# Layer-norm sums of one pass: from the output stage of the pass to the slots of the next pass

**Profiler page.** How to read it: one execution, slowest core, us unless ns; L and a number is a source line. 1 busy time by engine, 2 the same in 40 slices (tenths; PEclk the granted TensorE clock), 3 DMA queues, 4 the chain that set the end, 5 groups by cost and what they waited for, 6 DMA issues and landing times.

```text
span 2702.5 us, 58500 instructions; the slowest of 8 cores (2692.9 to 2702.5 us)
## 1 busy us (share of the span) xinstructions
PE 2568.5 (95%) x19704; PEld 1518.8 (56%) x20056; DVE 1537.5 (57%) x4491; ACT 1144.2 (42%) x2449; POOL 384.1 (14%) x718
## 2 busy tenths in 40 slices
PE   5999999999999999999999999999999999999994
PEld 2666556555565555655555544455555555655552
DVE  2556621556565566655556566645565567655645
ACT  1444422444444444534435344544444444444434
POOL 2111111111111111111111111111111221111100
PEclk8999999999999999999999999999999999999997
DMA  9666567777566665676656878776666999966663
GB/s 168 118 116 116 88 124 117 129 126 128 93 117 112 105 108 98 112 121 104 107 97 111 138 132 132 126 123 107 108 107 102 155 168 162 154 107 106 108 123 117
DMA packets 116160, 323.57 MB, mean 120 GB/s; under 512 B 12576, under 2 KB 42016, under 8 KB 115744
## 3 DMA queue, kind: packets, MB, share of 16 engines
q0 software_dynamic: 105888, 299.35, 67.7%
q1 hardware_dynamic: 9984, 20.47, 2.4%
HBM read 610.69 MB, written 8.39 MB: 229 GB/s over the span
## 4 chain that ended last, share of the span: by engine, by line
PE 91%; issue 3%; DVE 2%; DMA 2%; ACT 1%; POOL 0%; DVEq 0%; ACTq 0%; POOLq 0%
PE psum L456 59%; PE psum L489 18%; PE psum L560 2%; PE psum L545 2%; PE psum L532 2%; PE psum L502 2%; DMA arena<-mask 2%; PE psum L466 1%; PE psum L517 1%; PE psum L570 1%; PE psum L579 1%; DVE arena L872 1%; DVE arena L876 0%; ACT arena L644 0%; DVE arena L866 0%
## 5 line engine op out<-in xcount | busy, mean ns | idle before, releaser
L456 PE MATMUL psum<-arena 128*128 128x512 bf16 (+6 forms) x10873 | 1674.8, 308 | 59.2 <-DVE arena L885 17.0
L456 PEld LDWEIGHTS psum<-arena 128*128 128x128 bf16 x11120 | 906.8, 98 | 734.5 <-issue 70.5
L489 PE MATMUL psum<-arena 128*128 128x512 bf16 (+3 forms) x3497 | 546.4, 310 | 11.8 <-DVE arena L830 4.9
L810 DVE CUSTOM_DVE_ANT_0 arena<-psum,arena 128x256 f32<-128x256 f32 x608 | 270.7, 482 | 487.7 <-PE psum L532 487.5
L489 PEld LDWEIGHTS psum<-arena 128*128 128x128 bf16 x3584 | 292.8, 98 | 227.9 <-issue 16.6
L701 ACT ACTIVATE arena<-arena 128x257 f32<-128x257 f32 x608 | 302.2, 500 | 34.5 <-DVE arena L810 29.7
L977 POOL DMA_DIRECT2D arena<-wA x272 | 145.0, 534 | 1114.8 <-PE psum L456 910.9
L633 ACT ACTIVATE arena<-psum,arena 128x640 f32<-128x640 f32 (+3 forms) x128 | 98.3, 768 | 334.3 <-PE psum L456 334.3
L962 DVE SCALAR_TENSOR_TENSOR arena<-psum,arena 128x640 f32<-128x640 f32 (+3 forms) x128 | 101.1, 790 | 233.2 <-PE psum L489 232.0
L644 ACT ACTIVATE arena<-psum 128x640 f32<-128x640 f32 (+3 forms) x128 | 86.7, 678 | 333.2 <-PE psum L456 332.9
L822 DVE TENSOR_SCALAR arena<-arena 128x256 bf16<-128x256 f32 x608 | 187.7, 351 | 61.6 <-DVE arena L817 52.6
(11 more groups left out here) (69 smaller groups left out, 2023.4 us busy)
## 6 DMA issues: line engine op xcount, KB each, us to landing
arena<-wA POOLq DMA_DIRECT2D x272, 512.0 KB, 5.3
arena<-wG POOLq DMA_DIRECT2D x128, 512.0 KB, 5.2
arena<-wO POOLq DMA_DIRECT2D x128, 512.0 KB, 5.1
arena<-wE POOLq DMA_DIRECT2D x128, 64.0 KB, 5.4
arena<-xT SPq DMA_DIRECT2D x4, 1536.0 KB, 12.8
arena<-xT SPq DMA_DIRECT2D x4, 1280.0 KB, 9.9
outT<-arena SPq DMA_DIRECT2D x16, 320.0 KB, 2.3
arena<-wP POOLq DMA_DIRECT2D x32, 128.0 KB, 5.8
```

Source lines behind the costliest of these rows:

```text
L456: mm = pe.matmul(out[:, c:d], lhsT=W[:, dc, :], rhs=xh(p, dc, a + c, a + d), start=(dc == 0), stop=(dc == DC - 1))
L489: mm = pe.matmul(out[:, a:b], lhsT=W[:, c, :], rhs=ab(p, c)[:, a:b], start=(k == 0), stop=(k == DC - 1))
L810: dve.tensor_tensor_reduce(out=SC[:, k, hd, 0:256], in0=score_bank[:, hd * 256:hd * 256 + 256], in1=pair[:, hd, :], scale=-0.125, scalar=S ...
```

**Starting point.**

| quantity | before |
|---|---|
| time, median of 3 runs (lowest to highest) | 2754.82 us (2701.8 to 3186.61) |
| time of the profiled execution | 2704.91 us |
| its span on the slowest core | 2702.5 us |
| TensorE matmul busy | 2568.5 us (95%) |
| VectorE busy | 1537.5 us (57%) |
| ScalarE busy | 1144.2 us (42%) |
| GpSimd busy | 384.1 us (14%) |
| mean granted TensorE clock of that core | 0.986 |
| chain that ended last | PE 91%, issue 3%, DVE 2%, DMA 2%, ACT 1% |

**Reference program.**

```python
def layer_norm(x, gain, bias):
    xf = x.astype(jnp.float32)
    mu = jnp.mean(xf, axis=-1, keepdims=True)
    var = jnp.mean(jnp.square(xf - mu), axis=-1, keepdims=True)
    y = (xf - mu) * lax.rsqrt(var + LN_EPS)
    return (y * gain.astype(jnp.float32) + bias.astype(jnp.float32)).astype(x.dtype)

def hybrid_layer(x, p_i, w_in, b_in, w_out, ...):
    h = jnp.einsum('bsd,dc->bsc', x, w_in) + b_in
    q, k, v, g_attn, u_pool, g_pool = jnp.split(h, SPLIT_POINTS, axis=-1)
    a = banded_sink_attention(q, k, v, sinks, bias_hqk, valid) * jax.nn.silu(g_attn)
    b = multiscale_pool(u_pool, w_pool, pool_scale) * jax.nn.silu(g_pool)
    mix = jnp.einsum('bsc,cd->bsd', jnp.concatenate([a, b], axis=-1), w_out)
    ple = jax.nn.sigmoid(jnp.einsum('bsd,de->bse', x, w_gate_ple)) * jnp.einsum('bsp,pd->bsd', p_i, w_ple)
    return layer_norm(DEEPNORM_ALPHA * x + mix + ple, ln_gain, ln_bias)

for i in range(DEPTH):
    x = hybrid_layer(x, p[i], w_in[i], b_in[i], w_out[i], ...)
```

**Modification.** In all passes but the last, the sums are no longer taken in the output stage. In slots 2 to 17 of the next pass ScalarE squares one row in each slot into bf16. With the weight loads of slots 8 to 23 GpSimd adds one row, and its squares, to two float32 sums of [128 x tokens]. In slots 25, 29 and 33 TensorE multiplies up to two blocks of each sum by a 128 x 128 matrix of ones in float32, which leaves the sum over partitions on every partition. VectorE then takes mean and reciprocal root on [128 x 256], in up to 15 operations for each of the three parts, four of them in each slot. The spread matmuls, their evictions and the diagonals go, and `normalise` starts in chunk 0 of the output stage (in chunk 2 before). The last pass keeps the old way.

```diff
+ADD_AT = 8
+NROOT = 15
...
+        for d in range(16):
+            self.slots[2 + d].square.append(d)
+            self.slots[ADD_AT + d].add.append(d)
+        for k in range(3):
+            self.slots[25 + 4 * k].part.append(k)
+            for i in range(4):
+                self.slots[25 + 4 * k + i].root += [(k, 4 * i + m) for m in range(4) if 4 * i + m < NROOT]
...
+    def sums(q, k):
+        if q is first:
+            return A.view((rxh, rab)[k] + 20480, [6, 128], F32)
+        if q is final:
+            return A.view((gt_off + 5120, rab + 20480)[k], [q.nb, 128], F32)
+        return X[:, 5 * k:5 * k + q.nb, 0:128]
+    def squares(q, d):
+        if q is first:
+            return [(0, 4, A.view(rxh + 23552, [4, 128], BF16)), (4, 6, A.view(rab + 23552, [2, 128], BF16))]
+        at = 128 * (d % 2)
+        return [(0, q.nb, A.view(x_off, [DC, KEEP * 2], BF16)[:, 10:10 + q.nb, at:at + 128])]
...
     def normed_at(d):
-        return [] if d < 2 else [2 * d - 4, 2 * d - 3] if d < 4 else [d]
+        return [0, 1] if d == 0 else [d + 1] if d < DC - 1 else []
...
+        def sum_up(q, k):
+            a, b = stat_parts(q)[k]
+            if k == 0:
+                pe.wait_ge(*row_sum[q, DC - 1, 1])
+                pe.wait_ge(*b_out[q, 7])
+            else:
+                pe.wait_ge(*root_step[q, k - 1, 1])
+            for i in range(2):
+                mm = pe.matmul(sums_bank[:, i, 0:128 * (b - a)], lhsT=ONEF, rhs=sums(q, i)[:, a:b, :], start=True, stop=True)
+            mm.then_inc(*sums_mm.up((q, k)))
...
                 if s.kind == "v":
-                    if q is not None:
-                        stats(q, DC - 1)
                     v_chunk(p)
...
             for d in range(DC):
                 out_chunk(p, d)
-                if d:
-                    stats(p, d - 1)
-                if d < 2 and q is not None:
-                    spread(q, d)
+                if p is final and d:
+                    stats(d - 1)
...
+        def square(q, d):
+            bufs = 1 if q is first else 2
+            act.wait_ge(*y_out[q, d])
+            if d >= bufs:
+                act.wait_ge(*row_sum[q, d - bufs, 1])
+            for a, b, place in squares(q, d):
+                done = act.activation(out=place, in_=blocks(xrow(q, d))[:, a:b, :], func=AF.Square)
+            done.then_inc(*row_sq.up((q, d)))
...
+            if i == 0:
+                dve.wait_ge(*sums_mm[q, k])
+                done = dve.tensor_scalar(out=mean, in0=one, scalar1=1.0 / D, scalar2=None, op0=ALU.mult)
+            else:
+                dve.wait_ge(*root_step[q, k, i - 1])
...
+                elif i % 3 == 2:
+                    done = dve.tensor_tensor(out=tmp, in0=r, in1=r, op=ALU.mult)
+                elif i % 3 == 0:
+                    done = dve.scalar_tensor_tensor(out=tmp, in0=tmp, scalar=-0.5, in1=var, op0=ALU.mult, op1=ALU.mult)
+                else:
+                    done = dve.scalar_tensor_tensor(out=var if i == 13 else r, in0=tmp, scalar=1.5, in1=r, op0=ALU.add, op1=ALU.mult)
+            done.then_inc(*root_step.up((q, k, i)))
...
+        def add_row(q, d):
+            pool.wait_ge(*y_out[q, DC - 1])
+            row = blocks(xrow(q, d))
+            if d == 0:
+                pool.tensor_copy(out=sums(q, 0), in_=row).then_inc(*row_sum.up((q, d, 0)))
+            else:
+                pool.wait_ge(*row_sum[q, d - 1, 1])
+                pool.tensor_tensor(out=sums(q, 0), in0=sums(q, 0), in1=row, op=ALU.add).then_inc(*row_sum.up((q, d, 0)))
+            pool.wait_ge(*row_sq[q, d])
+            for a, b, place in squares(q, d):
+                if d == 0:
+                    done = pool.tensor_copy(out=sums(q, 1)[:, a:b, :], in_=place)
+                else:
+                    done = pool.tensor_tensor(out=sums(q, 1)[:, a:b, :], in0=sums(q, 1)[:, a:b, :], in1=place, op=ALU.add)
+            done.then_inc(*row_sum.up((q, d, 1)))
...
                 load(key)
+                if prev(p) is not None:
+                    for d in s.add:
+                        add_row(prev(p), d)
```

More of the change, by code:

```diff
@@ L108, in __init__ @@
         self.map = []
+        self.square, self.add, self.part, self.root = [], [], [], []
         self.score, self.turn, self.value = [], [], []
@@ L235, in build_program @@
     stat_bank = psum_t[:, 6, :]
+    sums_bank = psum_t[:, 5, :].rearrange("p (a b) -> p a b", a=2)
     value_bank = psum_t[:, 7, :]
@@ L284, in p_tile, with y_tile, diag_tile, root_tile @@
         return A.view(rxh + 12544 if p is first else pt_off, [2, p.N], BF16)
[L286 to L298, removed]
+    def y_tile(k, dch):
+        return A.view(gt_off + k * 2560, [2, final.N], BF16)[:, dch % 2, :]
+    def diag_tile(k):
+        return A.view(gt_off + 5120 + k * 2560, [final.N], F32)
+    def sums(q, k):
[9 more added lines that the diff above has]
+        return [(0, q.nb, A.view(x_off, [DC, KEEP * 2], BF16)[:, 10:10 + q.nb, at:at + 128])]
+    def root_tile(q, k, n):
+        if q is first:
+            return A.view((rxh, rab)[k] + 23552, [2, 128], F32)[:, 0:n, :]
+        return X[:, 10 + 2 * k:10 + 2 * k + n, 0:128]
+    def blocks(v):
+        return v.rearrange("p (a b) -> p a b", b=128)
+    def stat_parts(q):
+        return [(a, min(a + 2, q.nb)) for a in range(0, q.nb, 2)]
     def diff_tile(p, j):
@@ L322, in build_program @@
             through.append((p, "o", d))
-            if d < 2 and prev(p) is not None:
-                through.append((prev(p), ("r", "mr")[d], 0))
     through += [(final, "r", 0), (final, "mr", 0)]
@@ L345, in normed_at, with copied_at @@
     def normed_at(d):
-        return [] if d < 2 else [2 * d - 4, 2 * d - 3] if d < 4 else [d]
+        return [0, 1] if d == 0 else [d + 1] if d < DC - 1 else []
+    def copied_at(q, d):
+        if q is first and d in (13, 14):
+            return [13, 14] if d == 14 else []
+        return normed_at(d - 1) if d else []
     chunk_mm = sig("chunk_mm", chunks)
@@ L355, in build_program @@
     value_mm = sig("value_mm", of_subs)
-    stat_mm = sig("stat_mm", rows)
-    spread_mm = sig("spread_mm", [(p, k) for p in passes for k in ("r", "mr")])
+    stat_mm = sig("stat_mm", range(DC))
+    spread_mm = sig("spread_mm", ("r", "mr"))
+    sums_mm = sig("sums_mm", [(p, k) for p in passes[:-1] for k in range(len(stat_parts(p)))])
     k_out = sig("k_out", [(p, hd) for p in passes for hd in range(2)])
@@ L365, in build_program @@
     turn_out = sig("turn_out", of_subs)
-    y_hi = sig("y_hi", rows)
-    y_sq = sig("y_sq", rows)
-    spread_out = sig("spread_out", [(p, k) for p in passes for k in ("r", "mr")])
+    row_sq = sig("row_sq", [(p, d) for p, d in rows if p is not final])
+    y_hi = sig("y_hi", range(DC))
+    y_sq = sig("y_sq", range(DC))
+    spread_out = sig("spread_out", ("r", "mr"))
     ln_out = sig("ln_out", rows)
@@ L386, in build_program @@
     xh_out = sig("xh_out", [(p, d) for p in passes[2:] for d in range(DC)])
-    stat_step = sig("stat_step", [(p, k) for p in passes for k in range(16)])
+    stat_step = sig("stat_step", range(16))
+    root_step = sig("root_step", [(p, k, i) for p in passes[:-1] for k in range(len(stat_parts(p))) for i in range(NROOT)])
+    row_sum = sig("row_sum", [(p, d, k) for p, d in rows if p is not final for k in range(2)])
     ln_mul = sig("ln_mul", rows)
@@ L437, in free_bank @@
             else:
-                pe.wait_ge(*spread_out[p, kind])
+                pe.wait_ge(*spread_out[kind])
         def weights(key):
@@ L539, in turns @@
                 pe.wait_ge(*turn_out[sub_before(p, n)])
-            if n == 0 and no[p]:
-                pe.wait_ge(*stat_step[prev(p), 0])
             for hd in range(2):
@@ L562, in values, with stats, spread @@
             mm.then_inc(*value_mm.up((p, n)))
-        def stats(p, d):
-            pe.wait_ge(*y_sq[p, d])
+        def stats(d):
+            pe.wait_ge(*y_sq[d])
             if d == 0:
-                pe.wait_ge(*turn_out[last_sub(p)])
+                pe.wait_ge(*turn_out[last_sub(final)])
             for k in range(2):
-                for i in range(p.nb):
-                    mm = pe.matmul(stat_bank[:, k * p.nb + i:k * p.nb + i + 1], lhsT=y_tile(p, k, d)[:, i * 128:(i + 1) * 128],
+                for i in range(final.nb):
+                    mm = pe.matmul(stat_bank[:, k * final.nb + i:k * final.nb + i + 1], lhsT=y_tile(k, d)[:, i * 128:(i + 1) * 128],
                                    rhs=ONE[:, 0:1], start=(d == 0 and k == 0 and i == 0), stop=(d == DC - 1), skip_group_check=True)
-            mm.then_inc(*stat_mm.up((p, d)))
-        def spread(q, k):
-            key = (q, ("r", "mr")[k], 0)
+            mm.then_inc(*stat_mm.up(d))
+        def spread(k):
+            key = (final, ("r", "mr")[k], 0)
             free_bank(key)
[L577 to L580, removed]
+            pe.wait_ge(*stat_step[14 + k])
+            for a, b in splits(final.N):
```

(106 more changed lines are left out.)

**Effect.** Run time went up by 3.0%.

The changed kernel takes 1.030 times the time of before (95% interval 1.028 to 1.033): 2784.0 us against 2701.5 us. (Both are medians of the executions in which neither die of the chip ran at a lower clock than in the fastest; two of the three executions ahead of the prediction, the median of 2754.82 us among them, had a die that did.) It is slower by 82.5 us; the prediction said 27 us faster. (A pass has 50 slots, k, v, q and 47 more; the 51 in the description of the kernel is a miscount.)

What follows compares the result with a forecast made beforehand. TensorE was taken to bound the kernel, busy for 95% of the span. About 41 us of TensorE time removed, less 14 us of stalls from VectorE, took 2704 us to a forecast 2677 us, range 2650 to 2725 us.

Steps and rivals of the forecast that it cites:

- The step that failed: In the add slots: GpSimd's two adds and one 0.53 us weight issue fit about 5 us if an add takes under 2.2 us.
- The way to slower: Adds of 3 us overrun 16 slots a pass, squares hold ScalarE, then TensorE: 140 us, near 2800 us; slower-by-over-2% chance 0.14.
- The gain: TensorE time removed from the sums: ones matmuls about 31 us, spread less new float32 sums 7, short waits 3; together 41 us.
- The price of the roots: VectorE's 45 added operations per five-block pass, four in a slot, make it fall behind: 2 us stall a pass, 14 in all.
- the 5 us with 4.44 us busy: One stretch where the roots go: VectorE already 4.44 of 5 us busy, so 1.7 us more per slot puts it behind.

**Why the prediction was wrong.**

**The main cause of the outcome: GpSimd's adds hold VectorE.** In the changed kernel GpSimd does two adds, mostly of 128 x 640, in each of 16 slots of a pass, and VectorE's operations that read two SBUF tiles, or that copy or scale one, stand still meanwhile: a copy of 16 columns, 190 ns on average before, took 2.67 us, over two adds in a row. Slots 5 to 20 of passes 1 to 7, where the adds run, grew by 110.9 us, of which TensorE idled for 79.5 us and ran at a lower clock for the rest. With the adds narrowed to one column and everything else kept, that growth shrank to 1.4 us and the kernel took 2673.3 us, 1.0% less than before. With the adds alone put into the kernel before, it took 2795.0 us, 3.4% more.

The Trainium skill, "SBUF — State Buffer", section "Who interferes with whom", says that VectorE instructions with two SBUF inputs contend with GpSimd instructions that read SBUF, that copies and scalings in a mode that uses both ports contend with GpSimd too, and that the pair of ports goes to whichever issues first for its whole instruction while the other is blocked. The trace agrees: on average 901 ns against 228 for the scaling of 16 columns, 1156 against 826 for two SBUF tiles of 640 columns, 816 against 817 where one input is in PSUM. But a hold lasted longer here than one instruction: the copy of 16 columns stood still over two adds.

**The step that failed** is the sentence that GpSimd's two adds fit a slot if one takes under 2.2 us. An add of 640 columns takes 1.55 or 1.43 us, so the condition was met, but it was the wrong condition: it asked whether GpSimd has the time, and not what its adds cost VectorE. The sum had no term for that, and the term is 111 us. (Not all slots are 5 us long: in pass 6 they took 3.4 us before, and there GpSimd's 54.9 us of work are more than the 53.7 us of the 16 slots. But TensorE waited for weight transfers only 3.3 us in the whole kernel.)

**The way to slower** named nearly the right time (2800 us, measured 2784) by luck, with the wrong chain. It wanted an add of 3 us, a GpSimd that overruns, and squares that hold ScalarE. The adds were half as long. With all squares but one left out, so that ScalarE and the adds wait for nothing, the kernel took 2787.9 us. In the changed kernel ScalarE's squares waited 8.4 us in all for GpSimd.

**The gain came about as forecast.** 41 us were expected: 31 from the matmuls with a column of ones, 7 from the spread less the float32 sums that take its place, 3 from waits. The output stages of passes 1 to 7 became 50.2 us shorter and pass 0 6.4 us; the float32 sums, which now stand in the slots, keep TensorE busy for 18.4 us (18.6 were expected, twice 1.33 us in each of seven passes). That leaves about 38 us. The parts were not measured one by one. But the first two output chunks, where the two spread matmuls stood, gave back 30.6 us of the 50.2 (87.5 us before, 56.9 after), while those matmuls had been read as 3.6 us a pass, 25 us: in five of the seven passes the granted clock had been at its lower level there for part of the time (0.87 or 0.88 over the two chunks, 1.00 after).

**The price of the roots was near in sum, and spread otherwise than told.** 14 us of stall were expected from VectorE's 45 operations a pass, 2 us in each pass. Slots 26 to 37, where the roots run, grew by 23.3 us (23.4 with the adds narrowed), but up to 10.9 us of that are the float32 sums; about 12 us are left. Some 10 us of these lie in the two passes with narrow slots (about 4 and 6 us); the five wide passes lost about 2 us together. There VectorE kept its slack: the 5 us with 4.44 us busy, from which the stall was argued, were a peak, and over these twelve slots of that pass VectorE was busy for 39.5 of 63.2 us. So the sum of 14 us came near by luck of its parts.

Put together: without the hold the sum ends at 2673 us, near the 2677 us that were forecast; with it, at 2784.

**What to carry to other kernels.**

An idle GpSimd is not free where VectorE matters. For each GpSimd instruction that reads SBUF, as these adds do, price what VectorE does meanwhile: its operations with two SBUF inputs, its copies and scalings stand still for the rest of that instruction and of those that follow it without a gap, and this costs the kernel as soon as VectorE's own work and the held time fill the slots (64.5 us busy in slots that took 84.9 us before: no loss; 81.3 us in slots that took 69.6 us: 27 us). A VectorE busy time that rises in a stretch without new VectorE work, or a small operation with a long maximum (16 columns, 3171 ns), is held time.

**What the runs showed of the hardware that was not expected.**

A held VectorE operation waited over two adds that came back to back, and over three where the squares of a six-block pass lie in two pieces: up to 4060 ns for a scaling that takes 352 ns in the median. The first add of 640 columns kept its length (1542 to 1611 ns). The second, which waits for ScalarE's square, could be the one that is held, when it started after a gap and VectorE had got in between:

```profile
842.10 1.55 POOL L1081 TENSOR_TENSOR arena<-arena 128x640 f32<-128x640 f32 x1
...
842.58 1.77 DVE L801 SCALAR_TENSOR_TENSOR arena<-arena 128x640 f32<-128x640 f32 x1
...
843.70 1.91 POOL L1087 TENSOR_TENSOR arena<-arena 128x640 f32<-128x640 f32 x1
```

The first add ends at 843.65 us, the VectorE operation at 844.35 us, 0.70 us later, and the second add takes 1.91 us in place of 1.40. VectorE's operations with one input in PSUM ran through the adds unhurt (481 ns for the score sums, 482 before).

TensorE's short stalls cost more than their length: in slots 5 to 20 the 79.5 us of idling came with 31.4 us of matmuls made longer by the lower granted clock. And in the kernel before the clock was at its lower level around the float32 spread (0.50 from 1070.3 to 1071.8 us), where a chunk took 5.29 us in place of 4.51; what in that stretch lowered it, the spread or the short idle times ahead of it, was not tried.
